# LayerNorm statistics of the first 512-token tile: chunks and squares added on VectorE, two column sums on TensorE in place of sixteen

**Profiler page.** One profiled execution on the slowest core, in us unless ns is written; L12 is line 12 of the kernel. 1 busy time (PEld: TensorE's weight loads), 2 busy tenths in 40 slices (PEclk: granted clock), 3 DMA queues, 4 the chain that ended last, 5 costly groups with the idle time before them and its releaser, 6 DMA issues.

```text
span 1967.7 us, 32889 instructions; the slowest of 8 cores (1965.3 to 1967.7 us)
## 1 busy us (share of the span) xinstructions
PE 1898.1 (96%) x11824; PEld 987.5 (50%) x11824; DVE 881.0 (45%) x1446; ACT 796.2 (40%) x1395; POOL 139.8 (7%) x268
## 2 busy tenths in 40 slices
PE   0999999999999999999999999999999999999996
PEld 0666754444446544444455676444444564444444
DVE  0446553552324635525256656355231364552326
ACT  0565442651016427410267545256101642651036
POOL 1101000000000000000000000000000000001000
PEclk9999999999999999999999999999999999999999
DMA  9987563444444576456543125544444457449402
GB/s 185 232 129 124 103 138 67 75 73 72 81 77 85 119 161 118 79 123 153 86 103 70 23 46 118 96 67 66 82 80 72 81 121 174 76 66 152 72 1 86
DMA packets 60108, 193.44 MB, mean 98 GB/s; under 512 B 6960, under 2 KB 9008, under 8 KB 58672
## 3 DMA queue, kind: packets, MB, share of 16 engines
q0 software_dynamic: 38016, 136.20, 41.8%
q1 hardware_dynamic: 21936, 55.14, 9.3%
HBM read 300.24 MB, written 18.87 MB: 162 GB/s over the span
## 4 chain that ended last, share of the span: by engine, by line
PE 89%; DMA 4%; ACT 3%; issue 2%; DVE 2%; POOL 0%; DVEq 0%; ACTq 0%; SPq 0%; POOLq 0%
PE ps L872 84%; PE ps L948 2%; DMA T<-xT 1%; DMA wring<-w_qk 1%; PE ps L926 1%; DMA wring<-w_ada 1%; PE ps L1036 1%; PE ps L1028 1%; PE ps L972 1%; DVE T L1394 1%; DMA wfold<-u_t 1%; DVE T L1373 0%; DVE T L1405 0%; ACT L1182 0%; ACT L1210 0%
## 5 line engine op out<-in xcount | busy, mean ns | idle before, releaser
L872 PE MATMUL ps<-T,wring 128*128 128x512 bf16 (+1 forms) x5056 | 1100.2, 376 | 3.7 <-DVE T L1411 2.5
L872 PEld LDWEIGHTS ps<-T,wring 128*128 128x128 bf16 x5056 | 492.3, 98 | 592.8 <-issue 18.1
L872 PE MATMUL ps<-hT,wring 128*128 128x512 bf16 x1792 | 408.0, 380 | 15.4 <-ACT hT L1082 14.0
L1210 ACT ACTIVATE sg_t<-ps 128x512 f32<-128x512 f32 x176 | 103.6, 596 | 528.7 <-PE ps L872 528.6
L1411 DVE TENSOR_TENSOR T<-ps,sg_t 128x512 bf16<-128x512 f32 x176 | 121.0, 691 | 410.6 <-PE ps L872 366.3
L872 PEld LDWEIGHTS ps<-hT,wring 128*128 128x128 bf16 x1792 | 171.8, 98 | 220.5 <-issue 22.8
L1421 DVE SCALAR_TENSOR_TENSOR T<-ps,GA,T 128x512 f32<-128x512 f32 (+1 forms) x200 | 145.8, 729 | 153.4 <-PE ps L872 153.4
L872 PE MATMUL ps<-wring,hT 128*128 128x256 bf16 x1792 | 203.3, 274 | 0.8 <-DVE T L1344 0.4
L872 PEld LDWEIGHTS ps<-wring,hT 128*128 128x128 bf16 x1792 | 181.3, 107 | 22.2 <-issue 2.3
L1148 ACT ACTIVATE sg_t<-ps 128x512 f32<-128x512 f32 x128 | 74.9, 595 | 193.8 <-PE ps L872 193.7
L1099 ACT ACTIVATE T<-T 128x256 bf16<-128x256 f32 (+1 forms) x232 | 102.9, 476 | 67.6 <-DVE T L1294 67.5
(11 more groups left out here) (108 smaller groups left out, 1186.3 us busy)
## 6 DMA issues: line engine op xcount, KB each, us to landing
wring<-w_gate POOLq DMA_DIRECT2D x40, 512.0 KB, 6.7
wring<-w_up POOLq DMA_DIRECT2D x40, 512.0 KB, 7.4
T<-xT SPq DMA_DIRECT2D x32, 512.0 KB, 14.7
wring<-w_down POOLq DMA_DIRECT2D x32, 512.0 KB, 7.8
T<-xT SPq DMA_DIRECT2D x14, 1024.0 KB, 12.8
outT<-T SPq DMA_DIRECT2D x56, 256.0 KB, 4.1
wring<-w_ada POOLq DMA_DIRECT2D x24, 512.0 KB, 13.8
wring<-w_pi POOLq DMA_DIRECT2D x16, 512.0 KB, 6.2
```

Of the source, the lines that this page charges most:

```text
L872: ins = nc.tensor.matmul(out, lhsT, rhs, start=first and i == 0, stop=final and i == len(pairs) - 1)
L1210: fn(M.sg_t[:, plan.gate_slot[key], :], M.psum[plan.bank[key, "g"]][:, :], AF.Silu).then_inc(sem["silu"], 1)
```

**Timings so far.**

| | before |
|---|---|
| median of 3 runs | 1969.46 us (1969.37 to 1969.66) |
| profiled execution, its own time | 1968.73 us |
| span of its slowest core | 1967.7 us |
| PE busy | 1898.1 us (96%) |
| DVE busy | 881.0 us (45%) |
| ACT busy | 796.2 us (40%) |
| chain that ended last | PE 89%, DMA 4%, ACT 3%, issue 2%, DVE 2% |

**Reference program.**

```python
def layer_norm(x, g, b):
    xf = x.astype(jnp.float32)
    mu = jnp.mean(xf, axis=-1, keepdims=True)
    var = jnp.mean(jnp.square(xf - mu), axis=-1, keepdims=True)
    y = (xf - mu) * lax.rsqrt(var + LN_EPS) * g.astype(jnp.float32) + b.astype(jnp.float32)
    return y.astype(x.dtype)
...
        x = layer_norm(DEEPNORM_ALPHA * x + g1 * mixer_out, ln1_g[l], ln1_b[l])
        h2 = x * (1.0 + sc2) + sh2
        ffn = (jax.nn.silu(h2 @ w_gate[l]) * (h2 @ w_up[l])) @ w_down[l]
        x = layer_norm(DEEPNORM_ALPHA * x + g2 * ffn, ln2_g[l], ln2_b[l])
```

**Change tried.** For tt 0 of both norms ScalarE writes only the squares (bf16). VectorE adds the eight chunks of y, and the eight squares, in f32 into two strips of the statistics buffer, two additions per chunk from the second chunk on; the last two additions write bf16. They are queued one unit late: those of chunk m stand behind the residual addition of chunk m+1. TensorE then makes two column sums ("ssm"). In the first norm ssm stands where the last spe was, after the second unit of tt 1; in the second norm after the fourth, and mean and rstd each stand one unit later than they did. The pair buffers of tt 1 go from 7 to 5, and a group of three is issued when 5 are waiting instead of 6. Banks held for statistics are now given back only by the norm that holds them.

```diff
+    def sum_feed(self, key, m, c0, src):
+        self.sum_flush()
+        self.add("sq", key, m, c0, self.squared % 4, src)
+        self.sum_wait.append(("sum", key, m, c0, self.squared % 4, src))
+        self.squared += 1
+
+    def sum_flush(self):
+        if self.sum_wait:
+            self.add(*self.sum_wait.pop())
+
     def pair_feed(self, key, m, c0, src):
-        slot = self.paired % 7
+        slot = self.paired % 5
...
-        if len(self.pair_wait) > 5:
+        if len(self.pair_wait) > 4:
             self.pair_mm(3)
...
                 if tt == 0:
-                    self.stat_feed((b, hf, 1, 0), m, 0, 512, src)
+                    self.sum_feed((b, hf, 1, 0), m, 0, src)
                 else:
-                    while m < 2 and self.fed_wait and len(self.fed_wait) > 1 - m:
-                        self.stat_mm()
+                    self.sum_flush()
                     self.pair_feed((b, hf, 1, 1), m, 512, src)
...
         run(db[:2])
+        add("ssm", k0)
         add("mom", k0, 0, 512)
...
-                        self.pair_feed((b, hf, 2, tt), m, tt * 512, src)
-                        if tt == 1 and m == 3:
-                            add("pmom", k0, 0)
-                        if tt == 1 and m == 4:
-                            add("prstd", k0, 0)
-                        if tt == 1 and m >= 5:
+                        if tt == 0:
+                            self.sum_feed(k0, m, 0, src)
+                            continue
+                        self.sum_flush()
+                        self.pair_feed(k1, m, 512, src)
+                        if m == 3:
+                            add("ssm", k0)
+                        if m == 4:
+                            add("mom", k0, 0, 512)
+                        if m == 5:
+                            add("rstd", k0, 0, 512)
+                        if m >= 5:
                             bg.pop(0)()
...
+        elif k == "ssm":
+            key = u[1]
+            pe.wait_ge("ones", 3)
+            for j, (what, made) in enumerate((("mean", "sum_y"), ("square", "sum_sq"))):
+                pe.wait_ge(made, at[made, (key, KC - 1)])
+                bk = bank_for((key, what))
+                nc.tensor.matmul(M.psum[bk][:, :], M.onesm[:], M.sums(0, j, KC - 1), start=True, stop=True).then_inc(sem["stat_mm"], 1)
...
+        elif k == "sum" and u[2] > 0:
+            _, key, m, c0, slot, src = u
+            y = "y1" if src[0] == "d2" else "y2"
+            dve.wait_ge(y, at[y, src])
+            if m > 1:
+                dve.wait_ge("sum_y", at["sum_y", (key, m - 1)])
+            v.tensor_tensor(M.sums(0, 0, m), M.sums(0, 0, m - 1) if m > 1 else M.y(0, c0), M.y(m, c0),
+                            ALU.add).then_inc(sem["sum_y"], 1)
+            dve.wait_ge("squared", at["squared", (key, m)])
+            if m > 1:
+                dve.wait_ge("sum_sq", at["sum_sq", (key, m - 1)])
+            v.tensor_tensor(M.sums(0, 1, m), M.sums(0, 1, m - 1) if m > 1 else M.ybs_t[:, (slot - 1) % 4, :],
+                            M.ybs_t[:, slot, :], ALU.add).then_inc(sem["sum_sq"], 1)
```

More of the change, by code:

```diff
@@ L87, in __init__ @@
         self.paired, self.pair_wait = 0, []
+        self.squared, self.sum_wait = 0, []
         self.gate_slot, self.gates_made = {}, 0
@@ L346, in closing @@
             add(*src)
-            self.pair_feed(k0, m, 0, src)
+            self.sum_feed(k0, m, 0, src)
+        self.sum_flush()
         units = [self.ff1(b, hf, fg, fl, 1) for fl in range(nf)]
@@ L350, in closing @@
         units[1]()
-        self.pair_flush()
-        add("pmom", k0, 0)
+        add("ssm", k0)
+        add("mom", k0, 0, 512)
         units[2]()
-        add("prstd", k0, 0)
+        add("rstd", k0, 0, 512)
         bg = self.norm2(b, hf, k0, 0, 512, 0)
@@ L465, in __init__ @@
         self.bank, self.emptied_by = {}, {}
-        self.next_bank, self.held, self.last_use = 0, set(), {}
+        self.next_bank, self.held, self.last_use = 0, {}, {}
         self.slot, self.landed, self.slot_from = {}, {}, {}
         self.ring_order = []
-        self.gate_before, self.stat_before, self.pair_before = {}, {}, {}
+        self.gate_before, self.stat_before, self.pair_before, self.square_before = {}, {}, {}, {}
         self.stored = {}
         self.ring()
-        gate, stat, pair = {}, {}, {}
+        gate, stat, pair, summed = {}, {}, {}, {}
         for u in self.units:
@@ L537, in __init__ @@
                     stat[slot + j] = self.at["stat_mm", (key, m, what)]
+            elif k == "sq":
+                self.square_before[u] = summed.get(u[4])
+                self.tell((u[1], u[2]), "squared")
+            elif k == "sum":
+                _, key, m, c0, slot, src = u
+                if m > 0:
+                    self.tell((key, m), "sum_y", "sum_sq")
+                if m == 1:
+                    summed[(slot - 1) % 4] = self.at["sum_sq", (key, m)]
+                if m > 0:
+                    summed[slot] = self.at["sum_sq", (key, m)]
+            elif k == "ssm":
+                key = u[1]
+                self.take((key, "mean"), [("mean_sq", key)])
+                self.take((key, "square"), [("var", key)])
+                self.tell((key, KC - 1, "mean"), "stat_mm")
+                self.tell((key, KC - 1, "square"), "stat_mm")
             elif k == "pf":
                 _, key, m, c0, slot, src = u
-                old = [stat.get(2 * slot), stat.get(2 * slot + 1)] if slot < 3 else []
+                old = [stat.get(4), stat.get(5)] if slot == 0 else []
                 self.pair_before[u] = [v for v in [pair.get(slot), *old] if v]
@@ L549, in __init__ @@
                     pair[slot] = self.at["stat_mm", u]
-                    if slot < 3:
-                        stat[2 * slot] = stat[2 * slot + 1] = self.at["stat_mm", u]
+                    if slot == 0:
+                        stat[4] = stat[5] = self.at["stat_mm", u]
             elif k in ("mom", "pmom"):
@@ L555, in __init__ @@
                 self.tell(u[1], "var", "var_ln", "rstd")
-                self.held -= {self.bank[x] for x in (u[1], (u[1], "mean"), (u[1], "square")) if x in self.bank}
+                for x in (u[1], (u[1], "mean"), (u[1], "square")):
+                    if self.held.get(self.bank.get(x)) == x:
+                        del self.held[self.bank[x]]
             elif k == "scl1":
@@ L594, in take @@
         if hold:
-            self.held.add(i)
+            self.held[i] = key
         self.bank[key], self.emptied_by[key] = i, self.last_use.get(i, [])
@@ L702 @@
 den_ln den_exp nmul pi_mm pi_a pi_d kept bd_mm bd_a bd_d edge pgprep fold_mm fold_out ga_mm gb_mm at_mm bp_mm sig_a sig_b
-gated merged wo_mm y1 st_copy st_square pair_copy pair_square stat_mm mean_out mean_sq var var_ln rstd cen scaled h2 x1
+gated merged wo_mm y1 squared sum_y sum_sq st_copy st_square pair_copy pair_square stat_mm mean_out mean_sq var var_ln rstd cen scaled h2 x1
 fg_mm fu_mm silu dn_mm y2 fin ecv""".split()
@@ L775, in __init__ @@
         self.t12b = self.t12_t[:].bitcast(BF16)
+        self.st0b = self.st_t[:, 0, :].bitcast(BF16)
     @staticmethod
@@ L824, in pair, with sums @@
     def pair(self, slot, j):
-        if slot < 3:
-            return self.ybs_t[:, 2 * slot + j, :]
-        return self.t12b[:, slot - 3, 512 * j:512 * j + 512]
+        if slot == 0:
+            return self.ybs_t[:, 4 + j, :]
+        return self.t12b[:, slot - 1, 512 * j:512 * j + 512]
+    def sums(self, si, j, m):
+        return self.st0b[:, 512 * j:512 * j + 512] if m == KC - 1 else self.st_t[:, 1 + 2 * si + j, :]
     def x_stage(self, tt, m):
@@ L1156, in scalar_program @@
             fn(M.ybs_t[:, slot + 1, 0:w], M.y(m, c0, w), AF.Square).then_inc(sem["st_square"], 1)
+        elif k == "sq":
+            _, key, m, c0, slot, src = u
+            y = "y1" if src[0] == "d2" else "y2"
+            act.wait_ge(y, at[y, src])
+            act.wait_ge("sum_sq", plan.square_before[u] or 0)
+            fn(M.ybs_t[:, slot, :], M.y(m, c0), AF.Square).then_inc(sem["squared"], 1)
         elif k == "pf":
@@ L1166, in scalar_program @@
             mean = M.psum[plan.bank[key, "mean"]][:, 0:w]
-            act.wait_ge("stat_mm", at["stat_mm", (key, KC - 1, "mean")])
+            act.wait_ge("stat_mm", at["stat_mm", (key, KC - 1, "square")])
             nc.scalar.copy(M.st_t[:, 2 + 2 * si, 0:w], mean).then_inc(sem["mean_out"], 1)
```

**Outcome.** The edit saved 0.52% of the run time.

| | before | after |
|---|---|---|
| median | 1969.45 us | 1959.59 us |
| ratio | | 0.9948 (95% interval 0.9934 to 0.9962) |
| profiled execution, its own time | 1968.73 us | 1959.66 us |
| spans of the 8 cores | 1965.3 to 1967.7 us | 1954.3 to 1958.6 us |
| PE / DVE / ACT busy | 1898.1 / 881.0 / 796.2 us | 1883.8 / 942.2 / 757.9 us |

The kernel is 9.9 us faster, where 14.5 us were forecast. TensorE lost 14.3 us of busy time, VectorE gained 61 us, ScalarE lost 38 us. One of the four executions after took 2180.88 us, in a slower state at granted clocks of 0.88 to 0.97 that the kernel before was seen in as well; the ratio leaves it out.

A forecast was written before the change was run, and what follows sets the result against it. TensorE was taken to bound the second norm and the first norm's tile 0, VectorE and ScalarE the first norm after tile 1's second unit. 8 us plus 6.5 us off 1969.5 gave 1955 us, 1949 to 1962 eight times in ten.

The forecast's parts named there:

- In the first norm VectorE, at 1.87 us a chunk against TensorE's 1.73, falls behind, and TensorE waits about 1 us for the last addition.: First norm: VectorE falls behind by 0.14 us a chunk; last sum about 1 us after TensorE finishes tile 1's second unit.
- Behind the sums VectorE and ScalarE, which make the statistics and the next operand, set the pace.: First norm, after tile 1's second unit: VectorE and ScalarE bound the chain; their stretch moves as a whole, 2 us earlier.
- Each first norm gains 2 us.: Four first norms: 3.0 us of TensorE's column sums goes from each, but statistics start only 2 us earlier; 8 us.
- Each second norm gains 1.6 us, since VectorE has time to catch up.: Four second norms: pair sums of 2.05 us give way to two full sums of 0.43 us; 6.5 us in all.
- Nothing else changes.: Rest of the kernel: no further gain or loss counted; ScalarE loses eight copies per tile, which was not its limit.
- The feared other side: Both norms: mixed f32 and bf16 additions take 1.1 us, VectorE 2.9 us a chunk; about 1974 us; slower 0.04.

**Why the forecast had the direction right and a third of its gain did not come.**

The kernel is 9.9 us faster because TensorE, the limit of these stages, makes 112 column sums fewer (its busy time fell by 14.3 us). With the first norm alone changed the kernel was 6.6 us faster; with ScalarE's copies put back it was as fast as with the whole change (1958.5 against 1959.6 us), so the work taken from ScalarE is no part of it. The forecast was 14.5 us. Its terms:

- *In the first norm VectorE, at 1.87 us a chunk against TensorE's 1.73, falls behind, and TensorE waits about 1 us for the last addition.* Right: the spacing was 1.87 us and the wait 1.03 us. With VectorE's additions left out, all but the last, the wait was gone and the norm 1.1 us shorter.
- *Behind the sums VectorE and ScalarE, which make the statistics and the next operand, set the pace.* That reading of the chain was off, though it did no harm to the sum. TensorE worked on tile 1 in that stretch and stood 0.16 to 0.17 us for them in each norm before, and not at all after. From the last sum to the next feed-forward block it took 41.65 us before (core 0, 371.24 to 412.89) and 41.73 us after (core 1, 368.71 to 410.44): the gain arises wholly ahead of the sums, in TensorE's own time.
- *Each first norm gains 2 us.* It gained 1.6. The mis-sized part is what the column sums are worth: 3.0 us was forecast by TensorE's 0.43 us for two sums, and without the additions in the way 2.5 to 2.8 us came back. Of this about 0.1 us is that two sums that stand alone took 0.55 us (366.57 to 367.12), not 0.43, and about 0.1 us that behind them tile 1's pair sums go in three groups (0.77, 0.77 and 0.55 us) instead of two (0.77 and 1.20 us); the rest is not traced. Four norms: 1.5 us of the shortfall.
- *Each second norm gains 1.6 us, since VectorE has time to catch up.* Two of them gained 1.75 us (237.31 to 235.56 us from the feed-forward to the next half's gates), the last one about 2 us, which holds the scatter of the end. The one at the change of sequence gained nothing (269.11 to 269.30 us). This is the step that failed: the forecast took the removed sums as the only thing that moves there and did not look at which PSUM bank follows which. The program hands out eight PSUM banks in turn and keeps the bank of tile 1's statistics out of the turn until VectorE's read of it is listed. By its bank list, the second sequence's first five q/k units took banks 3, 4, 6, 7 and 0 before, with those statistics in bank 5, whose turn came while it was still kept out; after the change tile 0's statistics take two banks instead of one and tile 1's bank is taken one output chunk later, and the five units take 7, 0, 1, 2 and 3, with the statistics in bank 3. So that bank came round at the fifth unit, one unit after the last pair sums, and TensorE stood 1.78 us until VectorE had read it. With that bank passed over once and nothing else changed, the wait was gone, this stretch gained 1.74 us like the others, and the kernel took 1955.0 us.
- *Nothing else changes.* Two things did. The second sequence's attention lost 0.4 us (129.88 to 130.28 us), with the bank passed over as well (130.32 us), but not with the first norm alone changed (129.94 us); 0.27 us of it is one longer wait for a copy by ScalarE, and its cause stays open. And on the slowest core the granted clock fell to 0.50, the lower of TensorE's two levels, once more than on the slowest core before: there in the attention of the first sequence alone, after the change in that of the second as well, where 64 matmuls took 8.81 instead of 7.15 us, 1.66 us.

The sum can be followed between the slowest cores of the two profiles, whose spans are 9.1 us apart (1967.7 and 1958.6 us), 5.4 us less than forecast: 1.5 us by the first norms, 1.8 us at the change of sequence (1.6 us not gained, 0.2 us lost), 0.5 us in the attention, 1.7 us by the clock and 0.5 us that the core after was already later ahead of the very first norm, less 0.6 us that the other second norms gave beyond the forecast. The medians are 9.9 us apart; the 0.8 us between the two differences are scatter between executions.

The clock's share is read from two profiled cores and not from an experiment. Half clock in the second sequence's attention befell 5 of 8 cores after the change, 7 of 8 with the copies put back, 2 of 8 with the additions left out, and none before, with the first norm alone or with the bank passed over, in one profiled execution each. The three kernels that have it are the three with the wait at the change of sequence, but that wait lies 170 us earlier, and how one would lead to the other stays open. The kernel before loses time to the clock as well, at other places and in other executions, so it is not shown that the 1.7 us belong to the change.

The feared other side was that an addition with an f32 and a bf16 operand takes 1.1 us. It took 0.68 to 0.69 us, as the f32 ones do, and so did the one with two bf16 operands and an f32 result. The Trainium skill, "VectorE: DVE Perf Modes", section "What auto-detection actually checks", has the doubled rate of a two-operand addition only where every tensor is 16-bit, and the section on the TRN2 errata gives 691 ns for an f32 addition of 512 elements; the trace agrees with both: no addition here has 16-bit tensors alone, and each took 0.68 to 0.69 us.

**What to carry to other kernels.**

When work leaves the engine that limits a stage, price it by what that engine's next instruction waits for: the gain is what was removed, less the delay of the last result that must come back from the slower path. Where a change alters how many accumulator banks a step holds, list the next eight users of the ring; a bank that comes round one unit after its producer turns a gain into a wait, and passing over it once can give that back. Read the gain between fixed places of the chain, core by core, since a total holds the clock of the slowest core as well.

**What the runs showed of the hardware.**

The granted clock of TensorE fell to half, from the higher of its two levels (2.4 GHz) to the lower (1.2 GHz), on some cores and not on others, in one and the same execution and at the same place of the program: the three cores without it ended at 1954.3 to 1955.2 us, the five with it at 1957.1 to 1958.6 us. The Trainium skill, "TensorE: Matmul & The Clock Gate", section "What's actually happening", has the gate pass half or all of the pulses according to how busy TensorE has been; the windows agree as to the two levels (0.50 and 1.00). Why eight cores with the same program part there, no run here shows: in the 2 us ahead of that place TensorE was busy 0.95 us on a core whose clock then fell to 0.50 (core 7 after), and 0.95 us as well on two that kept 1.00 (core 1 after and core 3 before).
